# Layer norm: Pool's scale and bias on the residual rows wait until the low halves of the activation are written

**Trace summary.** The page is one execution under the profiler, slowest core; times in us unless marked ns, Lnnn a source line. Parts: engine busy times, 40 slices in busy tenths (PEclk is TensorE's granted clock), DMA queues, the critical chain, the costliest instruction groups (busy, mean ns, idle before and its releaser), DMA issues.

```text
span 2518.5 us, 35424 instructions
## 1 busy us (share of the span) xinstructions
PE 2251.1 (89%) x12277; PEld 1930.4 (77%) x12277; DVE 1622.7 (64%) x2581; ACT 1087.7 (43%) x1578; POOL 219.3 (9%) x196
## 2 busy tenths in 40 slices
PE   7998859899999977899999887879998997977997
PEld 6888749678878865688888785658887886965886
DVE  6774664366767655476776745557767765476766
ACT  5553321155544435465444344545544443403442
POOL 1000345000000010100000010020002002042000
PEclk9999869699999987899999986889998998988998
DMA  7664440156656632566576541036665663604762
GB/s 225 195 189 121 118 43 8 44 166 192 182 160 190 187 85 80 168 200 184 166 200 189 144 124 64 1 101 197 194 175 158 184 192 84 193 13 141 196 193 82
DMA packets 475020, 360.79 MB, mean 143 GB/s; under 512 B 13564, under 2 KB 439944, under 8 KB 474952
## 3 DMA queue, kind: packets, MB, share of 16 engines
q1 hardware_dynamic: 470112, 344.83, 47.2%
q0 software_dynamic: 4368, 14.88, 2.6%
q10 hardware_dynamic: 472, 0.20, 0.0%
HBM read 355.67 MB, written 4.19 MB: 143 GB/s over the span
## 4 chain that ended last, share of the span: by engine, by line
PE 81%; DVE 9%; ACT 3%; issue 3%; POOL 2%; DMA 1%; POOLq 0%; ACTq 0%; DVEq 0%
PE bank L802 27%; PE bank L817 19%; PE bank L804 13%; PE bank L419 8%; PE bank L465 6%; ACT arena L1958 1%; PE bank L1169 1%; PE bank L1185 1%; DVE x_res L506 1%; DVE act_split L695 1%; DVE act_split L693 1%; PE bank L1184 1%; DVE xn L657 1%; DMA raw_a<-in_ffn_w_up 1%; DVE arena L1948 1%
## 5 line engine op out<-in xcount | busy, mean ns | idle before, releaser
L802 PE MATMUL bank<-act_split,hi_a 128*128 128x512 f32 x2816 | 1015.1, 403 | 18.8 <-DVE act_split L695 14.9
L804 PE MATMUL bank<-act_split,lo_a 128*128 128x256 f32 x2816 | 797.3, 283 | 0.0
L342 DVE TENSOR_TENSOR lo_a<-raw_a,hi_a 128x1024 fp32r<-128x1024 f32 x484 | 572.2, 1221 | 204.7 <-ACT hi_a L336 204.4
L802 PEld LDWEIGHTS bank<-act_split,hi_a 128*128 128x128 f32 x2816 | 536.6, 191 | 153.0 <-issue 16.7
L336 ACT ACTIVATE hi_a<-raw_a 128x1024 fp32r<-128x1024 f32 x484 | 500.3, 1057 | 164.0 <-PE bank L804 82.6
L804 PEld LDWEIGHTS bank<-act_split,lo_a 128*128 128x128 f32 x2816 | 539.8, 192 | 6.2
L762 DVE TENSOR_REDUCE hf<-bank 128x256 f32<-128x512 f32 x176 | 121.7, 692 | 342.1 <-PE bank L804 342.1
L731 ACT ACTIVATE hi_b<-raw_b 128x1024 fp32r<-128x1024 f32 x176 | 186.8, 1061 | 237.2 <-PE bank L817 237.2
L817 PE MATMUL bank<-lo_b,h_hi 128*128 128x512 f32 x704 | 276.2, 392 | 0.0
L817 PE MATMUL bank<-hi_b,h_hi 128*128 128x512 f32 x704 | 276.1, 392 | 0.0
L817 PE MATMUL bank<-hi_b,h_lo 128*128 128x512 f32 x704 | 274.2, 389 | 0.0
(11 more groups left out here) (371 smaller groups left out, 2409.3 us busy)
## 6 DMA issues: line engine op xcount, KB each, us to landing
raw_a<-in_ffn_w_gate SPq DMA_DIRECT2D x176, 512.0 KB, 4.9
raw_a<-in_ffn_w_up SPq DMA_DIRECT2D x176, 512.0 KB, 6.0
raw_b<-in_ffn_w_down SPq DMA_DIRECT2D x176, 512.0 KB, 3.7
raw_a<-in_hgrn_w_in SPq DMA_DIRECT2D x32, 512.0 KB, 4.5
raw_a<-in_even_w_in SPq DMA_DIRECT2D x24, 512.0 KB, 4.9
raw_a<-in_nsa_w_in SPq DMA_DIRECT2D x16, 512.0 KB, 4.6
raw_a<-in_even_w_out SPq DMA_DIRECT2D x8, 512.0 KB, 3.9
raw_a<-in_odd_w_out SPq DMA_DIRECT2D x8, 512.0 KB, 4.6
```

Of the source, the lines that this page charges most:

```text
L342: dve.tensor_tensor(lo_a[:, slot, :], raw_a[:, slot, :], hi_a[:, slot, :].bitcast(F32), ALU.subtract).then_inc(a_lo_done, 1)
L802: pe.matmul(parts[:, :].rearrange("p (m t) -> p m t", m=2), hi_a[:, n % 4, w], act_split[:, :, k, :], start=(k == 0), stop=False)
L804: ins = pe.matmul(parts[:, 0:T], lo_a[:, n % 4, w], act_hi[:, k, :], start=False, stop=(k == KC - 1))
```

**Timings so far.**

| | before |
|---|---|
| time, median of 3 runs | 2520.48 us (2506.15 to 2521.67) |
| the profiled execution's own time | 2520.36 us |
| its span | 2518.5 us |
| mean granted TensorE clock | 0.918 |
| busy: TensorE, VectorE, ScalarE, Pool | 2251.1, 1622.7, 1087.7, 219.3 us |
| share of the chain that ended last: TensorE, VectorE, ScalarE, Pool | 81%, 9%, 3%, 2% |
| low half of the activation, L695 | on that chain with 1% of the span |
| high half of the activation, L693 | on that chain with 1% |
| normalisation, L657 | on that chain with 1% |

**Computes.**

```python
def _layer_norm(x, g, b):
    xf = x.astype(F32)
    mu = jnp.mean(xf, axis=-1, keepdims=True)
    xc = xf - mu
    var = jnp.mean(xc * xc, axis=-1, keepdims=True)
    return (xc * lax.rsqrt(var + LN_EPS) * g.astype(F32) + b.astype(F32)).astype(x.dtype)
...
    for i in range(DEPTH):          # DEPTH = 2
        x = _layer_norm(alpha * x + 0.5 * _swiglu_2(x, ffn1_w_gate[i], ffn1_w_up[i], ffn1_w_down[i]),
                        ln_gain[i, 0], ln_bias[i, 0])
        ...                         # y: sparse attention in layer 0, gated linear recurrence in layer 1
        x = _layer_norm(alpha * x + y, ln_gain[i, 1], ln_bias[i, 1])
        x = _layer_norm(alpha * x + 0.5 * _swiglu_2(x, ffn2_w_gate[i], ffn2_w_up[i], ffn2_w_down[i]),
                        ln_gain[i, 2], ln_bias[i, 2])
```

**Change tried.** In the five norms that are not the last, Pool waits for all eight low halves of the activation before it begins the four operations on the residual rows. The operations themselves, their order and their data stay as they are.

```diff
@@ layer_norm
             @block.gpsimd
             def _(pool):
                 pool.wait_ge(ln_loaded, 32 * n)
+                if not last:
+                    pool.wait_ge(xlo_done, counts["xp"] + KC)
                 for t in range(NT):
                     pool.wait_ge(dve_done, xs[t])
                     G(pool, pool.tensor_tensor(out=x[:, t, :], in0=xn[:, t, :], in1=ln_g[:, :], op=ALU.mult))
                     if not last:
                         G(pool, pool.tensor_tensor(out=x[:, t, :], in0=x[:, t, :], in1=ln_b[:, :], op=ALU.add))
```

**Outcome.** New time over old: 0.9917, so faster.

| | before | after |
|---|---|---|
| time, median | 2518.85 us (4 runs, 2506.15 to 2521.67) | 2493.99 us (4 runs, 2487.66 to 2503.09) |
| ratio | | 0.9917, 95% interval 0.9889 to 0.9945 |
| the profiled execution's own time | 2520.36 us | 2498.86 us |
| its span | 2518.5 us | 2497.0 us |
| mean granted TensorE clock | 0.918 | 0.926 |

The kernel is faster by 0.8%. The ratio taken on 2518.85 us is 20.9 us (13.9 to 28.0); the two medians lie 24.9 us apart.

What follows compares the result with a forecast made beforehand. The prediction took one serial VectorE chain to bound the five inner norms, with TensorE waiting. 12.3 us at projections plus 5.0 us at feed-forwards, together 17 us, from 2520.5 us gave about 2503 us, range 2487 to 2517.

Steps and rivals of the forecast that it cites:

- Three collisions per norm, 6.15 us: At the five inner norms: three VectorE operations lengthened by Pool's scale or bias; removing this saves 6.15 us per norm, 30.8 us.
- Nothing given back at the projections, 12.3 us: At the two norms followed by a projection: VectorE makes only weight low halves, so the full 2 x 6.15 = 12.3 us stays.
- A stall of 4.5 us at each feed-forward: Before the first hidden tile: four Pool turns, 8.0 us, against 3.5 us of slack make TensorE stall about 4.5 us.
- the clock after the stall: At the feed-forwards: TensorE's clock dropping to half after the longer stall, considered only on the other side, near 2525 us.
- the bad case: At the feed-forwards: PSUM reductions also take turns with Pool and the clock halves; each loses up to 9 us, ending near 2525 us.
- The sum per feed-forward, 1.65 us left: At the three norms followed by a feed-forward: 1.65 us of gain left at each after the stall, 5.0 us together.

**Why the prediction was right.**

The main cause of the outcome: with Pool's scale and bias out of the norm's serial chain, the kernel took 2494 us in place of 2519 us (ratio 0.9917, 0.9889 to 0.9945), a gain that comes from the two norms in front of a projection (5.8 and 8.3 us in the traces); the three in front of a feed-forward gave most of theirs back (0.7, 2.3 and 1.2 us are left of 6.6 on average). The prediction had this shape; two terms of its sum were off and one was missing, and they nearly cancelled.

- **Three collisions per norm, 6.15 us.** Predicted: three VectorE operations of the norm are long only because Pool's scale and bias run beside them, by 2.03 us at the second normalisation, 1.95 us at a low half and 2.17 us at a high half. All three went: these operations took 2.83, 2.64 and 2.59 us and now take 0.81, 0.69 and 0.42 us. At the first norm the first product came 16.7 us after the inverse root began before the change and 10.8 us after it, 5.9 us less. At the fifth norm TensorE asked for the first hidden tile 26.5 us after the inverse root before the change and 20.3 us after it, 6.2 us less. The cause was read rightly: VectorE and Pool take turns, and the VectorE operation ends just behind Pool's. The Trainium skill, page "SBUF — State Buffer", section "Who interferes with whom", says that the two engines share one pair of ports as an exclusive lock, which VectorE needs for copies and tensor-scalar operations in a two-port mode and, against Pool's reads, for operations with two SBUF inputs, but not for a reduction. This case's trace agrees: a cast took 2.59 us in place of 0.42 us, an operation with two SBUF inputs 2.64 us in place of 0.69 us, and two reductions out of PSUM inside a Pool operation kept their 0.68 us.
- **Nothing given back at the projections, 12.3 us.** Right in kind: with the change the weight low halves there do get longer (4.54 us for a pair in place of 2.35 us), and TensorE never waits for them. With the wait at these two norms alone the kernel was 17.6 us faster (11.3 to 23.9). The size was somewhat low, 12.3 us against the 14.1 us (5.8 and 8.3) of the stages: at the fourth norm a fourth collision had been missed. Pool clears a buffer of the recurrence right behind its scale and bias, and that met another high half, 2.16 us in place of 0.42 us. In the kernel before:

```profile
2106.05 2.66 POOL L2058 MEMSET arena<- 128x3072 f32 x1 [0.22 <-POOL x_res L667]
2106.22 0.69 DVE L695 TENSOR_TENSOR act_split<-arena,act_split 128x512 fp32r<-128x512 f32 x1
2106.83 2.16 DVE L693 CAST act_split<-arena 128x512 fp32r<-128x512 f32 x1
```

  It sat behind the operations that the new wait holds back, so it was moved with them. The first product came 18.4 us after the inverse root before the change and 10.8 us after it, 7.6 us less, and the stage gained 8.3 us.
- **A stall of 4.5 us at each feed-forward.** Predicted as four turns of Pool on VectorE, 8.0 us, before the first hidden tile is ready, on a slack of 3.5 us. Measured behind the fifth norm: the turns add 7.33 us, 0.62 us of which VectorE had spent waiting for TensorE in the kernel before, and counted from the last low half of the activation TensorE now asks for the tile 3.3 us later than it had been ready before. 7.33 - 0.62 - 3.3 = 3.4 us, against a stall of 3.46 us there and 10.9 us at the three. The step was right, and on average 0.9 us too long.
- **What the prediction's sum left out: the clock after the stall.** The sum put the fall of the clock at nothing and kept it for the bad case. It happened at all three feed-forwards: TensorE idle for 3.46 to 3.79 us, then a granted clock of 0.50 for 2.9 to 3.1 us, which at half speed costs about 1.5 us (half of the stretch). With Pool's four operations left out the feed-forward stages were 5.3 us shorter than after the change (196.5 against 201.8 us), of which the stall is 3.6 us; the other 1.7 us are put down to the slower clock by an estimate, since no run changes the clock alone.
- **The sum per feed-forward, 1.65 us left.** Measured: 1.4 us on average. With Pool's operations left out the stage was 6.6 us shorter than before (196.5 against 203.2 us), so the shorter norm gave 6.6 us and not 6.15 us; the stall took 3.6 us and not 4.5 us; the clock took about 1.7 us and not nothing: 6.6 - 3.6 - 1.7 = 1.3 us. The three misses, 0.5 and 0.9 us one way and 1.7 us the other, nearly cancel, and that is luck.
- **The bad case, near 2525 us.** It needed two things: the reductions out of PSUM take turns with Pool too, and the clock falls. The clock fell; the reductions kept their 0.68 us inside a Pool operation. A feed-forward lost 5.3 us, not 9 us. Its own terms do not give 2525 us either: with all five norms gaining 30.8 us and three losses of 9 us the time is 2517 us.
- **Is it the work, or its bunching?** With all of Pool's work done but its four operations begun one in every second hidden tile, the kernel took 2473.95 us, ratio 0.9855 (0.9802 to 0.9909), no slower than with the work left out (0.9857, 0.9806 to 0.9907). The feed-forward stages took 196.3 us on average, with the work left out 196.5 us, after the change 201.8 us. No wait for a hidden tile and no fall of the clock are left. So the loss was four turns in one tile, against a slack of about one and a half.

The forecast of 2503 us was a gain of 17 us. Measured by the ratio it is 20.9 us (13.9 to 28.0), and in the traces the stages between the norms gained 18.2 us. The measured median, 2494 us, lies 9 us below the forecast. The profiled execution lies 4 us below it, 3.3 us of that ahead of the first of these norms, where nothing was changed; the other 5 us lie between that execution and the median of the same kernel, of which executions lie up to 15 us apart.

**What to carry to other kernels.**

Work taken off a serial chain has to land somewhere: before moving a Pool operation that reads SBUF, count how many VectorE operations the next stage runs before TensorE needs the first result, and give each one a turn of Pool's length (here four turns added 2.21, 2.20, 0.89 and 2.03 us, and the reductions out of PSUM took none). If the turns exceed the slack, hold Pool's operations apart with waits on a progress semaphore that is there anyway; one operation in every second loop turn was worth 5.5 us per feed-forward in the stages here, 16.6 us in all. By the ratios it is 0.6%, with intervals that just overlap (0.9889 to 0.9945 for the change, 0.9802 to 0.9909 with the operations spread), and the total also holds stretches ahead of the norms that ran faster with the operations spread, so the stages are the better measure. A stall of TensorE can cost more than its own length (here 3.6 us of stall came with 5.3 us of loss), so ask of every new wait whether the clock falls behind it.

**What the runs showed of the hardware that was not expected.**

- The clock fell late or at the very end of a stall, so that nearly all of its low stretch hit work that ran without a gap: behind the fifth norm it was granted at 1.00 through the whole 3.46 us in which TensorE stood still, at 0.96 in the first microsecond of its new work, then at 0.50 for 2.9 us; behind norms 2 and 3 it was at 0.50 and 0.51 from the first product on, for 3.1 and 2.9 us.
- A Pool memset, which only writes, did not hold up a VectorE operation with two SBUF inputs (0.69 us inside it) but did hold up the cast right behind it (2.16 us). By the same section of the Trainium skill's page "SBUF — State Buffer", an operation with two SBUF inputs meets only a Pool operation that reads; the trace agrees.
